# Expert matrices in two half transfers, with the first halves of w3 and w1 handed back at half time

**Trace summary.** How to read it: one execution, slowest core, us unless ns; L and a number is a source line. 1 busy time by engine, 2 the same in 40 slices (tenths; PEclk the granted TensorE clock), 3 DMA queues, 4 the chain that set the end, 5 groups by cost and what they waited for, 6 DMA issues and landing times. The chain is left out here.

```text
span 2094.7 us, 28522 instructions
## 1 busy us (share of the span) xinstructions
PE 1768.7 (84%) x11226; PEld 971.5 (46%) x11226; DVE 615.4 (29%) x1565; ACT 316.2 (15%) x701; POOL 179.2 (9%) x280
## 2 busy tenths in 40 slices
PE   6998866886699999999589987769866999999994
PEld 3555555654343444344245555656443444334442
DVE  3034566554111110111121437674521111011102
ACT  1021243113100000000011123331210000000001
POOL 0002022200100000000000121122010000000000
PEclk8999889997799999999889998999968999999997
DMA  8562000023889999999776320000437999999993
GB/s 316 210 229 106 29 2 1 16 74 150 328 355 428 427 426 428 427 427 426 304 280 237 145 96 16 2 2 31 186 147 294 427 427 426 427 426 428 426 427 132
DMA packets 50648, 528.47 MB, mean 252 GB/s; under 512 B 5872, under 2 KB 7920, under 8 KB 15344
## 3 DMA queue, kind: packets, MB, share of 16 engines
q1 hardware_dynamic: 45216, 513.50, 59.5%
q10 hardware_dynamic: 3600, 7.28, 1.0%
q0 software_dynamic: 1728, 6.29, 0.7%
HBM read 512.37 MB, written 14.68 MB: 252 GB/s over the span
## 5 line engine op out<-in xcount | busy, mean ns | idle before, releaser
L1612 PE MATMUL bank<-arena 128*64 128x512 f32 x2048 | 472.0, 614 | 54.1 <-DMA arena<-in_exp_w 46.5
L1612 PEld LDWEIGHTS bank<-arena 128*64 128x64 f32 x2048 | 162.2, 140 | 357.4 <-issue 349.4
L490 PE MATMUL bank<-arena 128*128 128x385 f32 x704 | 240.0, 498 | 3.4 <-ACT arena L931 3.4
L1645 PE MATMUL bank<-arena 128*64 128x512 f32 x1024 | 226.8, 595 | 1.1 <-DVE arena L1732 1.1
L1727 DVE TENSOR_TENSOR arena<-arena,bank 128x512 f32<-128x512 f32 x32 | 22.0, 688 | 578.7 <-ACT arena L1757 578.7
L892 POOL TENSOR_TENSOR arena<-arena,const 128x256 f32<-128x256 f32 x168 | 123.8, 761 | 694.7 <-DVE arena L1236 563.9
L1619 PE MATMUL bank<-arena 128*128 128x384 f32 (+2 forms) x768 | 179.9, 384 | 1.4 <-ACT arena L1767 1.4
L490 PEld LDWEIGHTS bank<-arena 128*128 128x128 f32 x704 | 134.3, 194 | 94.5 <-issue 8.6
L1619 PEld LDWEIGHTS bank<-arena 128*128 128x128 f32 x768 | 120.9, 191 | 58.0 <-issue 24.3
L1645 PEld LDWEIGHTS bank<-arena 128*64 128x64 f32 x1024 | 70.8, 135 | 134.4 <-issue 134.4
L1799 POOL COPY arena<-arena 128x512 f32 x64 | 39.4, 616 | 855.6 <-PE bank L1612 769.4
(11 more groups left out here) (279 smaller groups left out, 1752.2 us busy)
## 6 DMA issues: line engine op xcount, KB each, us to landing
arena<-in_exp_w SPq DMA_DIRECT2D x200, 2048.0 KB, 16.9
arena<-in_w_mod SPq DMA_DIRECT2D x48, 1024.0 KB, 5.8
arena<-in_w_in SPq DMA_DIRECT2D x22, 1024.0 KB, 8.6
xrows<-arena SPq DMA_DIRECT2D x24, 256.0 KB, 3.8
arena<-in_w_out SPq DMA_DIRECT2D x8, 768.0 KB, 4.2
arena<-xrows ACTq DMA_DIRECT2D x10, 512.0 KB, 4.9
const<-in_const SPq DMA_DIRECT2D x1, 2245.5 KB, 11.1
arena<-in_w_rest SPq DMA_DIRECT2D x2, 1024.0 KB, 4.8
```

The source lines that it names most:

```text
L490: last = mm(b[:, 0:W - 2], w[:, c, j * P:(j + 1) * P], hT[:, c, 1:W - 1], start=(c == 0), stop=(c == KC - 1))
L1612: last = mm(b[HALF[j], :], Xg[:, c, j, :], unit[2 * m + j][:, c * DE:(c + 1) * DE], start=(c == 0), stop=(c == KC - 1))
L1645: last = mm(b[HALF[j], :], hidT[:, f_, j, :], unit[4 + j][:, lo:lo + 512], start=(f_ == 0), stop=(f_ == FC - 1))
```

**Starting point.**

| what | value |
|---|---|
| median of 3 runs | 2097.41 us |
| profiled execution, its own time | 2096.43 us |
| its span in the profile | 2094.7 us |
| TensorE matmuls busy | 1768.7 us (84%) |
| VectorE busy | 615.4 us (29%) |
| ScalarE busy | 316.2 us (15%) |
| GpSimd busy | 179.2 us (9%) |
| DMA bytes, mean rate | 528.47 MB, 252 GB/s |
| w1 and w3 products (L1612), busy | 472.0 us, 2048 matmuls |
| TensorE idle before L1612 | 54.1 us, of it 46.5 us on loads of expert matrices |
| expert loads | 200 of 2048 KB, median 16.9 us from issue to landing |

**Reference program.**

```python
def expert_block(args):
    x_blk, e = args
    hid = jax.nn.silu(x_blk @ w1[e]) * (x_blk @ w3[e])     # w1, w3: 1024 x 512
    return hid @ w2[e]                                     # w2: 512 x 1024
...
y = y.at[slot_tok].add(yb * slot_w[:, None])               # weighted sum into the tokens
x = x + mod[:, 5] * hier_moe(h2, ...)
```

**Change tried.** Each 2 MB load becomes two of 1 MB: columns 0 to 2047 of the slot (chunks 0 to 3 of w1 and w3, hidden chunks 0 and 1 of w2) and columns 2048 to 4095, each with its own semaphore. TensorE waits for the first halves of both experts, does their chunks, then waits for the second halves. After the first half's chunks of w3 and of w1 it signals (`w3_half_read`, `w1_half_read`), and the sync engine issues the next loads of those first halves at that point; the second halves are issued when the whole product is done, as before. For w2 TensorE waits for all four halves ahead of the down products, and all four are issued after them. The matmuls and their order stay as they are.

```diff
--- before.py
+++ after.py
@@ -1533,31 +1533,40 @@
 
                 @block.sync
                 def _(sp):
-                    def load(i, m, j):
+                    def load(i, m, j, half):
                         src = a[("exp_w1", "exp_w3", "exp_w2")[m]][bass.ds((layer * N_EXP + i * 2 + j) * P, P), :]
-                        sp.dma_start(unit[2 * m + j], src).then_inc(sem(f"unit{2 * m + j}"), 16)
-
-                    for j in range(2):
-                        load(0, 2, j)
+                        lo = half * 2048
+                        sp.dma_start(unit[2 * m + j][:, lo:lo + 2048], src[:, lo:lo + 2048])\
+                          .then_inc(sem(f"unit{2 * m + j}_{half}"), 16)
+
+                    for half in range(2):
+                        for j in range(2):
+                            load(0, 2, j, half)
                     with sp.Fori(1, PAIRS) as i:
-                        full_b(sp, i - 1, B_UP)
-                        for j in range(2):
-                            load(i, 1, j)
-                        full_a(sp, i - 1, A_UP)
-                        for j in range(2):
-                            load(i, 0, j)
+                        for m, first, whole in ((1, "w3_half_read", full_b), (0, "w1_half_read", full_a)):
+                            for half in range(2):
+                                if half:
+                                    whole(sp, i - 1, B_UP if m else A_UP)
+                                else:
+                                    sp.wait_ge(sem(first), i)
+                                for j in range(2):
+                                    load(i, m, j, half)
                         full_a(sp, i - 1, A_DOWN)
-                        for j in range(2):
-                            load(i, 2, j)
-
-                    full_b(sp, LAST, B_UP)
-                    for j in range(2):
-                        load(0, 1, j)
-                    full_a(sp, LAST, A_UP)
-                    for j in range(2):
-                        load(0, 0, j)
+                        for half in range(2):
+                            for j in range(2):
+                                load(i, 2, j, half)
+
+                    for m, first, whole in ((1, "w3_half_read", full_b), (0, "w1_half_read", full_a)):
+                        for half in range(2):
+                            if half:
+                                whole(sp, LAST, B_UP if m else A_UP)
+                            else:
+                                sp.wait_ge(sem(first), PAIRS)
+                            for j in range(2):
+                                load(0, m, j, half)
                     for u in range(4):
-                        sp.wait_ge(sem(f"unit{u}"), 16 * PAIRS)
+                        for half in range(2):
+                            sp.wait_ge(sem(f"unit{u}_{half}"), 16 * PAIRS)
 
                 @block.tensor
                 def _(pe):
@@ -1589,12 +1598,12 @@
                         pe.wait_ge(sem("xd_a_emptied"), ROW_TILES)
                         pe.wait_ge(sem("xd_b_emptied"), ROW_TILES)
 
-                    def loaded(i, m, j):
+                    def loaded(i, m, j, half):
 
                         if m == 2:
-                            pe.wait_ge(sem(f"unit{2 * m + j}"), i * 16 + 16)
+                            pe.wait_ge(sem(f"unit{2 * m + j}_{half}"), i * 16 + 16)
                         elif not (isinstance(i, int) and i == 0):
-                            pe.wait_ge(sem(f"unit{2 * m + j}"), i * 16)
+                            pe.wait_ge(sem(f"unit{2 * m + j}_{half}"), i * 16)
 
                     def up(i):
                         pe.wait_ge(sem("xg_ready"), i * 2 + 2)
@@ -1605,12 +1614,15 @@
                                 emptied_b(pe, i - 1, B_DOWN)
                             else:
                                 emptied_a(pe, i - 1, A_DOWN)
-                            for j in range(2):
-                                loaded(i, m, j)
-                            for c in range(KC):
+                            for half in range(2):
                                 for j in range(2):
-                                    last = mm(b[HALF[j], :], Xg[:, c, j, :], unit[2 * m + j][:, c * DE:(c + 1) * DE],
-                                              start=(c == 0), stop=(c == KC - 1))
+                                    loaded(i, m, j, half)
+                                for c in range(half * 4, half * 4 + 4):
+                                    for j in range(2):
+                                        last = mm(b[HALF[j], :], Xg[:, c, j, :], unit[2 * m + j][:, c * DE:(c + 1) * DE],
+                                                  start=(c == 0), stop=(c == KC - 1))
+                                if not half:
+                                    last.then_inc(sem("w3_half_read" if m else "w1_half_read"), 1)
                             last.then_inc(sem("b_filled" if m else "a_filled"), 1)
 
                     def scatter(chunks):
@@ -1633,8 +1645,9 @@
                         last.then_inc(sem("a_filled"), 1)
 
                     def down(i):
-                        for j in range(2):
-                            loaded(i, 2, j)
+                        for half in range(2):
+                            for j in range(2):
+                                loaded(i, 2, j, half)
                         emptied_b(pe, i, B_HT)
                         for half, b in ((1, bB), (0, bA)):
                             if not half:
```

**Estimate beforehand.** The prediction took the expert loads at 427 GB/s as the bound. Starting the stream 4 to 5 us sooner in each layer gave 8 to 10 us, about 1 us went to semaphores: 2097 - 8 = 2089 us, between 2079 and 2100.

**After the run.** Change in run time: +0.8%.

The changed kernel took 2115.1 us (median of 6 runs, 2113.61 to 2120.24) against 2098.8 us for the kernel before in the same comparison: a ratio of 1.008, 95% interval 1.0066 to 1.0094, so about 16 us slower. The profiled execution's span is 2112.1 us, 17.4 us longer.

The account below looks back on a forecast made before the run.

Parts of the forecast that it names:

- the rate of the loads holds: Expert stage: loads in 8 KB rows keep 427 GB/s, as w_mod's 1 MB transfers run at 418 to 442 GB/s.
- the stream of loads starts sooner in each layer: Start of the expert stage: first pair and the unbroken stream behind it shift by 4 to 5 us, 8 to 10 together.
- Loads set the pace, and in the unbroken stream an early hand-back buys nothing: Expert stage, 700 to 800 and 1700 to 2030 us: DMA full at 427 GB/s; early hand-back pays only at stream ends.
- The strongest way to a slower kernel: Expert loads: doubled transfers and completions lower the rate by 2% over about 2 x 440 us, 2107 us; slower 0.12.
- 8 us of gain: Whole kernel: the predicted saving, 2097 to 2089 us, also taken off in the slower case that ends at 2107 us.
- Gathered rows come 4 to 5 us sooner: Start of expert stage: 0.5 MB of gathered rows beside 8 KB matrix rows takes 3.7 us instead of 6.1.
- the sum: Start of expert stage: two gathered tiles, the third and fourth, used at 564.40 and 570.00 us, come 4 to 5 us sooner.
- w3's first half starts some 4 us earlier: Start of expert stage: w3's first-half load begins some 4 us earlier, helping the 4 to 5 us gain.
- the 1 us that the forecast put down for more semaphores: Whole kernel: more semaphores cost about 1 us, by estimate.
- The end of a layer pays little: Layer end, after 2030 us: loads last until about 2055 us, TensorE until 2056; a shorter TensorE tail only uncovers the loads.

**Why the prediction was wrong.**

The forecast was 2089 us, 8 us faster, from two steps: the rate of the loads holds, and the stream of loads starts sooner in each layer. Both failed, and the kernel became 16 us slower. The main cause is the length of the rows that a transfer moves. Cutting a matrix into column halves makes its rows 8 KB long instead of 16 KB, and the DMA engines, full in both kernels, then move 419 GB/s instead of 427. The kernel before with rows of 8 KB and nothing else changed ran at 419 GB/s and took 2118.4 us, 0.94% more than before.

- **"Loads set the pace, and in the unbroken stream an early hand-back buys nothing": held.** From the second pair to the end of a layer some 189 MB pass (w2 of one pair, 14 whole pairs of 12.58 MB, and the closing loads of 8.4 MB). That is 442.3 us at 426.7 GB/s and 450.6 us at 418.9 GB/s: 8.3 us a layer, 16.5 us for two. The kernel lost 16.3 us.
- **"The rate should hold, since the w_mod transfers of 1 MB in rows of 8 KB run at 418 to 442 GB/s": this step failed, and it is the main one.** It was read from six full slices of 1 us. In 1 us some 420 KB pass, about 51 rows of 8 KB, so one slice moves by 2% with each row that falls to its neighbour, and the slices scatter by 6%; no difference of 2% can be read from them. The halves, of the same size and row, gave 419 over 260 us. But scatter need not be all of it: the window of 42 to 48 us, which holds these w_mod transfers unchanged in all eight kernels traced here, moved 415 to 430 GB/s, 425 on average, nearer to 427 than to 419. Why they run faster than the halves of experts is open; one other kernel read each half of an expert from one contiguous block of 1 MB, as w_mod is read, and stayed at 419.
- **"The strongest way to a slower kernel is that twice as many transfers, each with its own completion, lower the rate by 2%, 2107 us": right in the size of the loss, wrong in the mechanism and the time.** The rate fell by 1.9%; no row stood behind the 2%, so the agreement is luck. But with one transfer for the same half of both experts, and so no more completions than before, it stayed at 419 GB/s and the time at 2113.3 us, 0.83% above the kernel before; with each half read from one contiguous block it was 419 GB/s and 2116.9 us, 0.97% above. What all kernels that lose this 1% share is the row of 8 KB. The time came to 2107 us, and not to 2115, only because 8 us of gain were taken off, and these did not come.
- **"Gathered rows come 4 to 5 us sooner beside shorter matrix rows, so the stream starts 4 to 5 us sooner in each layer": right for the first tiles, wrong for the path behind them; this step failed too.** In the kernel before with rows of 8 KB and nothing else changed, the third tile was used 8.2 us after its issue instead of 10.2, and with rows of 32 KB 14.2 us; the order is as forecast. But the sum stopped at the fourth tile, and pair 0's transposes wait for the fifth. It is issued only after the third has left its buffer, and with rows of 8 KB alone it was used at 573.23 us, about when the DMA engines ran empty (572.5 us), in the changed kernel at 570.40 us (569.5 us). So, as far as the traces show, shorter rows brought the early tiles sooner and the last one not: with rows of 8 KB alone pair 0's transposes began 55.2 us after the layer's first load, before 55.4 us. Then TensorE lost time. In the kernel before it did the last two tiles without a pause, and its granted clock rose from 0.50 (1.2 GHz) to 1.00 (2.4 GHz) by 575 us; with rows of 8 KB alone it waited ahead of each tile, the clock was 0.50 until 580 us, and the down products took 9.08 us instead of 7.09. The second pair began 66.1 us after the first load instead of 63.8 us.
- **"w3's first half starts some 4 us earlier": it was 3.1 us, and it only made up for that.** The first load of the second pair's w3 was issued at 541.95 us instead of 545.01. In the changed kernel pair 0's transposes began 1.5 us sooner than before (573.20 us instead of 574.70), the down products, at a clock of 0.78 instead of 1.00, took 8.09 us instead of 7.09, and the second pair started at 583.08 us instead of 583.09; in layer 1 it gained 0.3 us. Without the early hand-back, with halves still waited for, the kernel was 1.12% slower than before, with it 0.80%. It paid for the late start that comes with short rows. No run measured the 1 us that the forecast put down for more semaphores.
- **"The end of a layer pays little": held.** Starting on a half lets TensorE end its last pair sooner against the stream. In the kernel after, its last matmuls end at 2068.3 us, while the DMA engines are busy until about 2072.6 us (share 0.52 from 2070 to 2075 us); in the kernel before, the two ended at 2056.1 and about 2054.6 us. The closing loads, which the sync engine waits for, end the layer in both kernels: the next work starts 9.9 us after the engines fall idle, and 10.0 us before the change. That is read from the traces; a kernel without those loads was not run.

The windows of the kernel after and then of the kernel before, for the clock and for the end, show it (columns: stretch, its length, busy us of five engines, granted clock, DMA share, GB/s):

```profile
570.00:575.00 5.00, 3.70 (x15) 2.93 (x15) 1.36 (x2) 0.63 (x2) 0.78 (x2) 0.50 0.00 0
575.00:580.00 5.00, 4.84 (x18) 1.77 (x20) 0.16 (x2) 0.46 (x1) 0.45 (x1) 0.78 0.02 5
...
2070.00:2075.00 5.00, 0.00 (x0) 0.00 (x0) 0.00 (x0) 0.00 (x0) 0.00 (x0) 0.73 0.52 216
```

```profile
570.00:575.00 5.00, 4.17 (x19) 3.33 (x20) 1.38 (x2) 1.20 (x2) 0.00 (x0) 0.62 0.03 13
575.00:580.00 5.00, 4.45 (x24) 2.01 (x24) 0.80 (x2) 0.49 (x1) 1.23 (x2) 1.00 0.02 5
...
2050.00:2055.00 5.00, 4.39 (x20) 3.42 (x21) 0.00 (x0) 0.56 (x1) 0.00 (x0) 1.00 0.91 387
```

**What to carry to other kernels.**

Where full DMA engines set the pace, a split is priced by what it does to the contiguous row, before anything that it does to waits: halves by columns cost 1.9% of the rate here, while merging the two experts' rows to 32 KB gained 0.9%. Read a rate from a long stretch, not from slices that hold some fifty rows, and check it on the transfers that the change makes. And when a transfer shares the engines with a stream, a stream of longer rows delays it: the gathered tile took 8.2, 10.2 and 14.2 us beside rows of 8, 16 and 32 KB. But follow the path to the tile that is needed last: a gain on the tiles ahead of it did not reach the next stage here.

**What the runs showed of the hardware.**

The rates of the expert stream lie on one line. 2 MB take 5.007 us at 418.9 GB/s (rows of 8 KB), 4.915 us at 426.7 (16 KB) and 4.869 us at 430.7 (32 KB); these are 108.91, 110.95 and 111.98 MB in 260 us. Each of the 16 engines moves 16, 8 and 4 rows in that time, so a row adds about 11 ns in either step, by estimate. Without rows it would be 4.82 us, or 435 GB/s, an estimate by extending the line. The Trainium skill, "DMA: Bandwidth & Descriptors", "Where 436 GB/s comes from", gives 435.2 GB/s as the ceiling of the 16 ports of SBUF, and the extended line agrees. The w_mod transfers, in rows of 8 KB at some 425 GB/s over 6 us, do not lie on it, so the line stands for the long stream of expert matrices alone.

Transfers of 64 partitions ran at 211 GB/s with the engines full (share of the queue 101.0%), half of the 427 GB/s of 128 partitions, although both halves of a matrix had been issued one behind the other. The Trainium skill, "SBUF — State Buffer", "Door 1: The DMA port swizzle", says that partitions 0 to 63 reach only 8 of the 16 ports and gives some 218 GB/s for it, and, under "Can I just issue two DMAs to hit both halves?", that two such transfers do not add up; this run agrees with both.
